# A decoder trunk on eight cores: squares summed by TensorE, scores moved behind the next pair's products, z by one SiLU

### Which function is being tuned?

```python
h = _rmsnorm(x, pre_norm_g[i])
proj = h @ w_in                                   # 3 groups of q, k, v and a gate z
q = _apply_rope(qkv[:, :, 0], cos, sin)
k = _apply_rope(qkv[:, :, 1], cos, sin)
for g, (window, dilation) in enumerate(((128, 1), (512, 4), (2048, 16))):
    o_g, lse_g = _dilated_window_attention(q[:, :, g], k[:, :, g], v[:, :, g], dilation, window // dilation)
wts = jax.nn.softmax(jnp.stack(lses, axis=0), axis=0)
o = jnp.sum(wts[..., None] * jnp.stack(outs, axis=0), axis=0)
y = (o * jax.nn.silu(z)) @ w_out
x = x + _rmsnorm(y, post_norm_g[i])
x = x + (p[i] @ ple_w_proj[i]) * jax.nn.sigmoid(x @ ple_w_gate[i])
```

### Which lines change?

TensorE adds the squares of each block of x to a sum in PSUM between the first key products, so the adds on the other engines go. All eight blocks of x have places of their own. Score steps 2 and 3 of a pair come behind the next pair's first two key products, and their masks, exponentials and divisions move with them. Queries are rotated in the second part of their PSUM bank, which is free again only when they are rotated. z takes one SiLU on ScalarE in place of an exponential there and three operations on VectorE, with four places instead of two. A step of mixing and one of the third group's products now alternate by halves. The constants and positions are sent for by ScalarE's queue, and the low parts of x are interleaved with the angles.

```diff
-        x = [places[:, k % XSLOTS * SEQ:(k % XSLOTS + 1) * SEQ] for k in range(KC)]
+        x = [places[:, k * SEQ:(k + 1) * SEQ] for k in range(XSLOTS)]
...
+        x += [keep.cos[:], keep.sin[:], deep.rearrange("p a b -> p (a b)")[:, 0:SEQ]]
...
-        q_straight, q_turned = rope[:, 4 * HALF:4 * HALF + NQ], rope[:, 4 * HALF + NQ:4 * HALF + 2 * NQ]
-        z_norm = [m.sb(f"z_normed{i}", [P, NQ]) for i in range(2)]
+        q_turned = rope[:, 4 * HALF:4 * HALF + NQ]
+        z_norm = [m.sb(f"z_normed{i}", [P, NQ]) for i in range(ZRING)]
...
-        POOL_ADDS = KC // 2
-        LAST_ADDS = KC - 1 - POOL_ADDS
+        squares = [rstd[:], keep.g.rearrange("p k n -> p (k n)")[:, 0:SEQ]]
...
+        def query_part(hp, c):
+
+
+            return bank_of(hp, c)[:, NQ:2 * NQ]
+
+        def qstep(hp, c):
+            return QSTEPS * hp + {2: 0, 1: 2, 0: 3}[CHUNKS[c][1]]
...
                 for k in range(KC):
-                    if k >= XSLOTS:
-                        for s in (s_hhi, s_hlo, s_sq, s_hq):
-                            sp.wait_ge(s, k - XSLOTS + 1)
+                    if k == KC - 2:
+                        w.load(sp, K1)
                     sp.dma_start(x[k], a.xk[k * P:(k + 1) * P, :]).then_inc(s_x[k], 16)
...
-                for i in range(1, NRAW):
-                    if i == NRAW - 1:
-                        sp.wait_ge(s_last, LAST_ADDS)
+                for i in (Q2, K0, Q1, V0, Q0, V1):
...
+                    elif c0 < NKQ and c0 not in KEY_CHUNKS:
+                        pe.wait_ge(s_rotq, NG * h0 + NG - CHUNKS[c0][1])
...
+                        if k > 0:
+                            sum_squares(k - 1)
+                    sum_squares(KC - 1)
+
+                def sum_squares(k):
+
+                    pe.wait_ge(s_sq, k + 1)
                     for r in range(RES):
-                        last = pe.matmul(bank_o[32 * r:32 * r + 32, 0:NL], keep.ones[:, 0:32], rstd[:, r * NL:(r + 1) * NL], start=True, stop=True)
+                        last = pe.matmul(bank_o[32 * r:32 * r + 32, 0:NL], keep.ones[:, 0:32], squares[k % 2][:, r * NL:(r + 1) * NL],
+                                         start=k == 0, stop=k == KC - 1)
                     last.then_inc(s_sum, 1)
...
-                def mix(k):
+                def mix(k, s):
...
-                def third_group(k):
...
+                def third_group(k, part):
...
+                    each = HPAIRS // 2
+                    for hp in range(part * each, (part + 1) * each):
...
                         project(hp, 0)
+                        scores(hp - 1, 2)
                         transpose_v(hp - 1, 3)
                         project(hp, 1)
+                        scores(hp - 1, 3)
                         transpose_v(hp - 1, 4)
                         project(hp, 2)
+                        project(hp, 3)
                         transpose(hp - 1, 0)
-                        project(hp, 3)
                         transpose(hp - 1, 1)
                         project(hp, 4)
                         times_v(hp - 1, 0)
...
                         project(hp, 2)
+                        spread(0)
+                        spread(1)
                         project(hp, 3)
+                        spread(2)
+                        spread(3)
                         project(hp, 4)
-                        sum_squares()
-                        project(hp, 5)
-                        for piece in range(len(PIECES)):
-                            spread(piece)
-                        for c in range(6, CV):
+                        spread(4)
+                        spread(5)
+                        for c in range(5, CV):
                             project(hp, c)
 
                     project(hp, CV)
-                    if hp == 0:
-                        project(hp, CV + 1)
+                    project(hp, CV + 1)
                     scores(hp, 0)
-                    if hp > 0:
-                        project(hp, CV + 1)
                     transpose_v(hp, 0)
+                    project(hp, CV + 2)
                     scores(hp, 1)
-                    transpose_v(hp, 1)
-                    project(hp, CV + 2)
-                    scores(hp, 2)
-                    transpose_v(hp, 2)
-                    scores(hp, 3)
+                    for j in (1, 2):
+                        transpose_v(hp, j)
                     if hp == 0:
                         turn_rstd()
 
                 last = HPAIRS - 1
+                project_z(0)
+                scores(last, 2)
                 transpose_v(last, 3)
-                project_z(0)
+                project_z(1)
+                project_z(2)
+                scores(last, 3)
                 transpose_v(last, 4)
-                project_z(1)
+                project_z(3)
                 transpose(last, 0)
-                project_z(2)
                 transpose(last, 1)
-                project_z(3)
+                project_z(4)
                 times_v(last, 0)
+                project_z(5)
                 transpose(last, 2)
-                project_z(4)
+                project_z(6)
                 transpose(last, 3)
-                project_z(5)
+                project_z(7)
                 times_v(last, 1)
-                project_z(6)
-                project_z(7)
                 pe.wait_ge(s_pT, RES * HPAIRS)
-                for kind, k in MIX:
-                    if kind == "x":
-                        mix(k)
-                    else:
-                        third_group(k)
+                for k in range(KC + 1):
+                    for part in range(2):
+                        if k < KC:
+                            mix(k, 2 * part)
+                            mix(k, 2 * part + 1)
+                        if k > 0:
+                            third_group(k - 1, part)
...
-                def z_exp(hp):
+                def z_silu(hp):
                     act.wait_ge(s_zn, hp + 1)
-                    act.activation(zsil[:, hp, :], z_norm[hp % 2][:], ACT.Exp, scale=-1.0).then_inc(s_ez, 1)
+                    act.activation(zsil[:, hp, :], z_norm[hp % ZRING][:], ACT.Silu).then_inc(s_ez, 1)
...
+                act.dma_start(keep.consts[:], a.consts).then_inc(s_consts, 16)
+                for r in range(RES):
+                    act.dma_start(pos_i[32 * r:32 * r + 32, :], a.pos[r, :].partition_broadcast(32)).then_inc(s_pos, 16)
+                act.wait_ge(s_const, 1)
+                act.activation(warm[:], keep.ones[:, 0:1], ACT.Sqrt)
                 w.act_hi(act, 0)
                 act.wait_ge(s_gain, 16)
                 LAG = 2
                 for k in range(KC + LAG):
+                    if k == KC - 1:
+                        w.act_hi(act, 1)
                     if k < KC:
                         act.wait_ge(s_x[k], 16)
                         act.activation(h[0][:, k, :], x[k], ACT.Copy, scale=chan[:, PRE0, k:k + 1]).then_inc(s_hhi, 1)
                     if k >= LAG:
                         i = k - LAG
-                        if i == KC - LAG:
-                            w.act_hi(act, 1)
-                        wait(act, s_add, i - len(slots))
-                        act.activation(squares[i], x[i], ACT.Square).then_inc(s_sq, 1)
-                w.act_hi(act, 2)
+                        wait(act, s_sum, i - 1)
+                        act.activation(squares[i % 2], x[i], ACT.Square).then_inc(s_sq, 1)
 
                 act.wait_ge(s_consts, 16)
-                act.activation(warm[:], keep.consts[:, 3:4], ACT.Sqrt)
-                act.wait_ge(s_sum, 1)
+                act.wait_ge(s_sum, KC)
                 act.activation(rstd_c, bank_o[:, 0:NL], ACT.Sqrt, scale=1.0 / DM, bias=keep.consts[:, 3:4]).then_inc(s_std, 1)
                 act.wait_ge(s_chain, ANGLES)
                 for i in range(2):
                     last = act.activation(table[i], table[i], ACT.Sin)
                 last.then_inc(s_sin, 1)
-                w.act_hi(act, 3)
-
+                w.act_hi(act, 2)
+
+
+                act.wait_ge(s_hlo, KC)
+                act.wait_ge(s_hq, KC)
                 for piece, (_, to, half) in enumerate(PIECES):
+                    if piece == 4:
+                        w.act_hi(act, 3)
...
+                    if before:
+                        exps(hp - 1, 2)
+                        exps(hp - 1, 3)
...
                         v_copy(hp, 0)
-                        exps(hp, 0)
                         v_copy(hp, 1)
                         w.act_hi(act, n + 6)
+                        exps(hp, 0)
+                        v_copy(hp, 2)
                         exps(hp, 1)
-                        v_copy(hp, 2)
-                        exps(hp, 2)
-                        exps(hp, 3)
                 for hp in range(HPAIRS):
-                    z_exp(hp)
+                    z_silu(hp)
...
-                    wait(pool, s_sc, 4 * hp)
+
+                    wait(pool, s_sc, 4 * hp if j > 0 else max(0, 4 * hp - 2))
...
```

(163 more changed lines are left out.)

10 lines of the change are left out of this document (removed).

### What does the profiler show before the change?

One profiled execution on the slowest core, in us unless ns is written; L12 is line 12 of the kernel. 1 busy time (PEld: TensorE's weight loads), 2 busy tenths in 40 slices (PEclk: granted clock), 3 DMA queues, 4 the chain that ended last, 5 costly groups with the idle time before them and its releaser, 6 DMA issues. The chain is left out here.

```text
span 681.2 us, 12144 instructions; the slowest of 8 cores (676.4 to 681.2 us)
## 1 busy us (share of the span) xinstructions
PE 611.3 (90%) x4596; PEld 572.0 (84%) x4596; DVE 461.4 (68%) x955; ACT 273.6 (40%) x683; POOL 252.4 (37%) x249
## 2 busy tenths in 40 slices
PE   3788599989989999999999999987799989898888
PEld 2677488988988989889889889987788989898888
DVE  3878856868868768768768768662855243699723
ACT  5545131433433433333333343335355042589741
POOL 3835424616616616517517517300000010199210
PEclk9779779999999999999999999999899999899999
DMA  7826101311311411411401401413356776477671
GB/s 208 254 78 215 62 1 62 119 70 63 120 68 62 137 50 63 149 38 64 159 28 63 161 26 63 156 31 125 119 171 203 245 270 214 133 244 219 182 248 32
DMA packets 24778, 84.64 MB, mean 124 GB/s; under 512 B 3056, under 2 KB 4752, under 8 KB 24592
## 3 DMA queue, kind: packets, MB, share of 16 engines
q1 hardware_dynamic: 24720, 83.86, 37.9%
HBM read 83.33 MB, written 0.52 MB: 123 GB/s over the span
## 5 line engine op out<-in xcount | busy, mean ns | idle before, releaser
L145 PE MATMUL all_bank_p<-layer_h_hi,all_w_hi 128*128 128x336 f32 (+2 forms) x480 | 166.4, 347 | 15.1 <-DVE layer_h_lo L1038 15.1
L146 PE MATMUL all_bank_p<-layer_h_lo,all_w_hi 128*128 128x336 f32 (+2 forms) x480 | 161.6, 337 | 0.0
L147 PE MATMUL all_bank_p<-layer_h_hi,all_w_lo 128*128 128x336 f32 (+2 forms) x480 | 161.6, 337 | 0.0
L193 POOL TENSOR_TENSOR all_w_lo<-all_w_raw,all_w_hi 128x1024 fp32r<-128x1024 f32 x39 | 92.9, 2383 | 152.1 <-ACT all_w_hi L187 152.1
L145 PEld LDWEIGHTS all_bank_p<-layer_h_hi,all_w_hi 128*128 128x128 f32 x480 | 92.2, 192 | 22.2 <-issue 15.4
L147 PEld LDWEIGHTS all_bank_p<-layer_h_hi,all_w_lo 128*128 128x128 f32 x480 | 91.9, 191 | 6.2
L146 PEld LDWEIGHTS all_bank_p<-layer_h_lo,all_w_hi 128*128 128x128 f32 x480 | 92.3, 192 | 5.3
L768 ACT ACTIVATE at_x_or_values_and_prob<-all_bank_t,at_rstd_of_keys 128x80 f32<-128x80 f32 (+1 forms) x128 | 31.0, 325 | 128.2 <-PE all_bank_t L532 128.2
L936 DVE TENSOR_TENSOR at_rope_parts_or_mixed<-all_bank_p,all_sin 64x160 f32<-64x160 f32 (+3 forms) x120 | 69.7, 581 | 1.6
L933 DVE TENSOR_TENSOR at_rope_parts_or_mixed<-all_bank_p,all_cos 128x160 f32<-128x160 f32 (+3 forms) x60 | 35.2, 586 | 49.6 <-PE all_bank_p L147 36.3
L756 ACT ACTIVATE at_x_or_values_and_prob<-at_x_or_values_and_prob,at_bias 80x712 f32<-80x712 f32 x32 | 28.5, 891 | 84.4 <-DVE at_bias L996 84.4
(11 more groups left out here) (243 smaller groups left out, 1230.0 us busy)
## 6 DMA issues: line engine op xcount, KB each, us to landing
all_w_raw<-w SPq DMA_DIRECT2D x136, 512.0 KB, 4.4
at_x_or_values_and_prob<-xk SPq DMA_DIRECT2D x8, 512.0 KB, 7.4
all_w_raw<-xt SPq DMA_DIRECT2D x8, 512.0 KB, 3.6
ta_pp_weights<-pw SPq DMA_DIRECT2D x1, 1024.0 KB, 7.3
all_h_queries<-xq SPq DMA_DIRECT2D x1, 640.0 KB, 9.0
all_cos<-pw SPq DMA_DIRECT2D x1, 512.0 KB, 7.0
all_sin<-pw SPq DMA_DIRECT2D x1, 512.0 KB, 7.6
result<-ta_result SPq DMA_DIRECT2D x8, 64.0 KB, 1.5
```

Of the source, the lines that this page charges most:

```text
L145: pe.matmul(out, lhs[0], rhs[0], start=first, stop=False)
L146: pe.matmul(out, lhs[0], rhs[1], start=False, stop=False)
L147: return pe.matmul(out, lhs[1], rhs[0], start=False, stop=last)
L193: eng.tensor_tensor(self.lo[n % NW][:], self.raw[SPLIT[n] % NRAW][:], f(self.hi[n % NW][:]), ALU.subtract).then_inc(self.s_lo, 1)
```

### How long did it take before?

| what | us |
|---|---|
| median of 3 runs | 681.53 |
| lowest and highest | 680.78, 685.72 |
| profiled execution | 682.99 |
| its span, slowest core | 681.2 |
| TensorE busy | 611.3 (90%) |
| VectorE busy | 461.4 (68%) |
| ScalarE busy | 273.6 (40%) |
| GpSimd busy | 252.4 (37%) |

### What did the forecast say?

TensorE was taken to bound the head-pair loop, waiting for others at the start and around z. Gains 18 + 9 + 9 = 36 us, less 1, took 681.5 to 646.5, set at 645 for a shorter half-clock stretch; range 633 to 660.

### What happened to the run time?

Run time went down by 4.4%.

| | before | after |
|---|---|---|
| median, us | 681.66 (680.78 to 685.72, 4 runs) | 652.27 (649.42 to 654.51, 4 runs) |
| ratio to before | | 0.9556, 95% interval 0.9496 to 0.9615 |
| span of the profiled execution, slowest core | 681.2 | 647.6 |
| TensorE, VectorE busy | 611.3, 461.4 | 599.7, 389.8 |

A forecast was written before the change was run, and what follows sets the result against it.

The forecast's parts named there:

- 18 us to the start: Before the first scores: sum of squares, rotations and scores some 15 us earlier, two deferred scores about 3 more.
- 9 to the pairs: Head-pair loop: deferred scores close most, not all, of some 2 us TensorE idle in each of seven pairs.
- 9 to z with the mixing: Around z: one SiLU, a ring of four and half-steps of mixing give back about 9 us, clock's share included.
- 1 for a table load: An extra table load costs 1 us, taken off the summed gain of 36 us.
- The reason given for the 15 us: At the start: sum ends at 30 to 31 us, not 46.5; VectorE work between it and the scores stays.
- the deferred scores should close most: In a full pair TensorE is busy 49.78 of 52 us; deferral closes most of some 2 us, 9 in all.
- The 3 us that deferral was to give in the first pair: At the start: scores two and three of the first pair, moved behind product work, give about 3 us.
- The strongest way to a slower kernel: Pairs: VectorE releases PSUM banks late, TensorE waits some 4 us and drops to half clock; 696 us, slower 0.02.
- The wait of 4.7 us for one z: Around z: TensorE waits 4.7 us for one normalised z, within its 31.00 busy of 40 us.

### Why was the prediction right in sum, and where its steps failed?

The forecast was 645 us in a range of 633 to 660, and 652.27 was measured against 681.66 before. It gave 18 us to the start, 9 to the pairs and 9 to z with the mixing, less 1 for a table load; on core 0 the traces have 16.0, 1.8 and 14.4, 32.0 in all (16.8, 2.3 and 13.0 in the mean of the eight cores). That the sum held is in part luck: two misses went opposite ways.

**The main cause is the earlier start, 16.0 of 32.0 us on core 0.** The squares are no longer added by GpSimd and VectorE but by TensorE between the first key products, so that their sum ends at 29 to 32 us instead of 44 to 47. With the adds put back and TensorE's order left as changed, the first scores came at 73.35 us instead of 61.85; with its order put back too, at 76.60; before the change they came at 77.83. So the adds make 11.5 us by themselves, and TensorE's order, which puts sum and tables ahead of the next chunks, 3.25 (11.0 and 4.2 in the mean of the eight cores). The adds cost in two ways: with them TensorE waited 3.1 us for the last one, and already its last key products ended 7.3 us later, above all because two angle operations, ahead of the last operand in VectorE's order, took 4.82 us together while GpSimd subtracted and added, instead of 0.48. The forecast expected the last sum at 30 to 31 us and rotation and scores 15 us earlier; the sum ended at 31.9 and they came 15.3 and 17.4 us earlier on the slowest cores. Places of their own for all blocks of x, part of the same change, add 0.35 us on core 0 and 1.5 in the mean.

**The reason given for the 15 us left something out.** The forecast took VectorE's work between sum and scores to stay as it was. It shrank: on core 0 the first rotation came 13.8 us earlier, and from it to the first scores it took 24.6 us instead of 26.8. The masked copies of the queries took 380 ns from PSUM, where from SBUF they took up to 2.5 us. With the queries alone back in SBUF, TensorE waited 5.97 us for them and the first scores came 8.2 us later, at 70.09: half of the 16.0 us hangs on their place. This and the adds overlap (8.2 and 11.5 of 16.0), and so the two prices can't be added.

**The step that failed worst is the pairs: "the deferred scores should close most" of 2 us in each.** The waits for masks went, and others came. On core 0 a pair took 50.33 us before and 50.08 after, 1.5 us in six pairs instead of 9 in seven. A table of four kernels (us for a pair on core 0, mean of six; the other cores agree within 0.06) sets the two parts of the change that act in a pair against each other. The first kernel differs from the others in start and z as well:

| | scores in their own pair | two steps deferred |
|---|---|---|
| queries in SBUF | 50.33 (before) | 50.06 |
| queries in PSUM | 49.18 | 50.08 (after) |

The two parts do not add up. With the scores in their own pair the place of the queries is worth 1.15 us; with the scores deferred it is worth nothing. With the queries in SBUF the deferral gains 0.27 us; with them in PSUM it loses 0.90. All seven kernels with the deferral took 50.05 to 50.09 us a pair on core 0, wherever their queries lay, which fits waits of the deferral's own. The change would thus have been better without its deferral: with it alone undone, cores 0 to 5 took 8.6 us less than in the changed kernel. The timelines of TensorE, and of ScalarE below it, for one pair of the changed kernel on core 0 show how:

```profile
144.80 0.47 PE L528 MATMUL all_bank_t<-all_ident,at_x_or_values_and_prob 80*128 80x80 f32 x4 [0.70 <-DVE at_x_or_values_and_prob L982]
150.34 0.50 PE L547 MATMUL all_bank_o<-at_x_or_values_and_prob 128*64 128x80 f32 x8 [1.22 <-issue]
```

```profile
144.28 0.89 ACT L765 ACTIVATE at_x_or_values_and_prob<-at_x_or_values_and_prob,at_bias 80x712 f32<-80x712 f32 x1 [6.38 <-DVE at_bias L995]
...
145.17 0.95 ACT L777 ACTIVATE at_x_or_values_and_prob<-all_bank_t,at_rstd_of_keys 128x80 f32<-128x80 f32 x4
...
147.16 1.06 ACT L187 ACTIVATE all_w_hi<-all_w_raw 128x1024 fp32r<-128x1024 f32 x1
148.25 0.97 ACT L777 ACTIVATE at_x_or_values_and_prob<-all_bank_t,at_rstd_of_keys 128x80 f32<-128x80 f32 x4
149.11 1.13 ACT L785 ACTIVATE at_deep_prob<-all_bank_t,at_rstd_of_keys 64x20 f32<-64x20 f32 x4
```

The last exponential of the deferred scores stands ahead of the copies of the first two transposed probabilities in ScalarE's order, and so does, between the two copies, a high part of the next weights. ScalarE has no pause from 144.28 on. The second copy ends at 150.24, and the product with the values starts at 150.34, after 1.22 us that the profile puts down to no engine. That ScalarE's order causes this wait is read from these times and from the program's wait for those copies; a shorter ScalarE order was not tried. The 0.70 us ahead of the second transpose end with a read of its bank by VectorE, which stands behind the mask of the last deferred score step. The 3 us that deferral was to give in the first pair did not come either: from the first pair's scores to the second's it was 56.4 us before and 56.1 after.

**The strongest way to a slower kernel had the wrong sign.** It had queries in PSUM hold the banks and make TensorE wait some 4 us in each pair. No wait for a bank with queries is in the trace of the changed kernel; their place is a gain of 8.2 us at the start and neutral in its pairs (50.06 and 50.08 us).

**z and the mixing were mis-sized: 9 us forecast, 14.4 measured on core 0 and 13.0 in the mean of the eight cores.** With the exponential and three VectorE operations put back, this stretch was 8.8 us longer: TensorE waited 5.30 us for copies that VectorE made only behind its work on the last z, and 1.78 us for another, with its granted clock at 0.72 instead of 1.00 between 456 and 475 us. With whole mixing steps it was 2.9 us longer. That leaves 2.7 us on core 0 (1.1 in the mean), if the prices add at all. The new order of z, scores and copies gave none of it, as with the old order and the scores in their own pair the stretch was 77.3 us against 77.9; the four places were not tried alone. The wait of 4.7 us for one z, which the forecast counted among what z would give back, hardly shrank. On the slowest core of the changed kernel, timelines of TensorE and ScalarE:

```profile
453.74 4.63 PE L613 MATMUL all_bank_p<-all_h_queries,all_w_raw 128*128 128x160 f32 x16 [4.15 <-DVE at_z_normed L972]
```

```profile
451.63 1.28 ACT L747 ACT_TABLE_LOAD   x1
452.92 1.74 ACT L747 ACTIVATE at_silu_z<-at_z_normed 128x160 f32<-128x160 f32 x7
```

The fifth z has no place before the first SiLU is done. So the extra table load, charged with 1 us in the forecast, took 1.28 us and lies on the path of this wait.

### What carries over to other kernels?

A wait that a reordering removes is a gain only if the work that it moved is not what the next wait hangs on: follow the moved masks and exponentials to their readers in each engine's order, and not only TensorE to its next product. Where one change bundles several parts, take two that act in one stage apart as a table of two by two; here the deferral gained 0.27 us a pair with the queries in SBUF and lost 0.90 with them in PSUM, so that neither has one price. Where small operations of VectorE vary eightfold in time in the trace of before, ask what stands beside them on GpSimd, and whether their operands can come from PSUM.

### What did the runs show of the hardware?

The same masked copy of 128x160 elements took 290 to 2437 ns from SBUF in the kernel before, 374 to 386 ns from PSUM in the changed one. The sum of a query's two rotated parts, ahead of that copy, took 324 to 2387 ns with both parts in SBUF and 332 or 333 with one of them in PSUM. The 290 ns show that PSUM is not the faster source when nothing disturbs; it is the steady one. GpSimd's subtractions of 128x1024 elements took 2.4 us, as long as the slowest of the copies. With the squares added by GpSimd and VectorE again, two angle operations of 128x256 took 4.80 us together, where they took 0.48 in the changed kernel; GpSimd was in a subtraction of 3.04 us and then in an add of 2.39 us for nearly all of that time. VectorE's add of 128x1024 behind them took 3.38 us beside another add of GpSimd, and the next two 1.23 us each with GpSimd idle.

The Trainium skill, "SBUF — State Buffer", section "Who interferes with whom", says that VectorE and GpSimd lock a shared pair of ports for a whole instruction, that `tensor_scalar` can need it in the modes that use two ports, as can a VectorE instruction with two SBUF inputs against a GpSimd one that reads SBUF, and that a VectorE instruction with at most one SBUF input outside those modes does not contend. The traces agree with both halves, 2437 ns against 386 at most; no run here removed GpSimd's work alone.
